# Reordering one step of an expert pipeline: the tile's rest ahead of the row work on VectorE, the GELU behind the rounding on ScalarE

### What does this kernel compute?

```python
def _peer(h, l, p):                      # per block xb of 128 tokens
    q = (xb @ wq).reshape(P, PEER_HEADS, 2, D_HALF)
    s = jnp.einsum('phcd,ckd->phck', q, sk)
    sv, si = lax.top_k(s, PEER_TOPK)
    ...                                  # 16 of the 16 x 16 sums: fv, eidx
    gate = jax.nn.softmax(fv, axis=-1)
    act = jax.nn.gelu(jnp.einsum('phkd,pd->phk', eu[eidx], xb), approximate=False)
    return jnp.einsum('phk,phkd->pd', gate * act, ev[eidx])
```

### What does the change do?

VectorE: within a step, the rest of tile e + 4, the coefficients' rest and the last gate of a stage now stand ahead of the rows. The table `RESTS_AT`, which put the rests of tiles 80, 81 and 83 after steps 78, 79 and 81, and those of 84 and 85 after 81, is gone: each rest stands in step e - 4. ScalarE: within a step the GELU stands after the coefficient copies and the rounding. The order of the loads is the same.

```diff
-RESTS_AT, _at = {e: [] for e in range(N_START, SEQ_TILES)}, 0
-for _e in range(N_START + SPLIT, SEQ_TILES):
-    if KIND[_e] == "D":
-        _at = max(_at, _e - 2 if KIND[_e - RING] == "N" else _e - SPLIT)
-        RESTS_AT[_at].append(_e)
...
                             act.wait_ge(tile_used, val(i, 4, E0 + e + 1 + SPLIT))
-                            if stage.what[k] == "u":
-                                act.activation(... bank[(6, 5)[n % 2]][:, 0:TL], ACT.Gelu)\
-                                   .then_inc(gelu_done, 1)
-                                n += 1
                             if k in own and not last:
                                 coef_hi(i + 1, k)
                             if k in whole and not last:
                                 coef_copy(i + 1, k)
                             target = after if last else stage.kind
                             if target is not None and target[k] != "N":
                                 round_tile(l, e + SPLIT, it=i)
+                            if stage.what[k] == "u":
+                                act.activation(... bank[(6, 5)[n % 2]][:, 0:TL], ACT.Gelu)\
+                                   .then_inc(gelu_done, 1)
+                                n += 1
...
+                            if e + SPLIT < SEQ_TILES and KIND[e + SPLIT] == "D":
+                                rest(e + SPLIT)
+                            if k in split_v(stage) and i + 1 < stage.bodies:
+                                coef_lo(at, i + 1, k)
+                            if i == stage.bodies - 1 and k == 3 and stage.gq is not None:
+                                gate(g - 1)
                             for _ in range(stage.rows[k]):
                                 take_row(row)
                                 row += 1
-                            if i == stage.bodies - 1 and k == 3 and stage.gq is not None:
-                                gate(g - 1)
-                            if k in split_v(stage) and i + 1 < stage.bodies:
-                                coef_lo(at, i + 1, k)
-                            for x in RESTS_AT[e]:
-                                rest(x)
```

More of the change, by code:

```diff
@@ L1006, in body @@
                             act.wait_ge(tile_used, val(i, 4, E0 + e + 1 + SPLIT))
-                            if stage.what[k] == "u":
-                                act.activation(buf4[:, stage.uq % 2, bass.ds(val(i, stage.n_u, stage.u0 + n), 1), :]
-                                               .rearrange("p o t -> p (o t)"), bank[(6, 5)[n % 2]][:, 0:TL], ACT.Gelu)\
-                                   .then_inc(gelu_done, 1)
-                                n += 1
                             if k in own and not last:
@@ L1018, in body @@
                                 round_tile(l, e + SPLIT, it=i)
+                            if stage.what[k] == "u":
+                                act.activation(buf4[:, stage.uq % 2, bass.ds(val(i, stage.n_u, stage.u0 + n), 1), :]
+                                               .rearrange("p o t -> p (o t)"), bank[(6, 5)[n % 2]][:, 0:TL], ACT.Gelu)\
+                                   .then_inc(gelu_done, 1)
+                                n += 1
                     if stage.vq is not None:
```

### What did one profiled run look like?

The page is one execution under the profiler, slowest core; times in us unless marked ns, Lnnn a source line. Parts: engine busy times, 40 slices in busy tenths (PEclk is TensorE's granted clock), DMA queues, the critical chain, the costliest instruction groups (busy, mean ns, idle before and its releaser), DMA issues.

```text
span 2782.7 us, 55108 instructions
## 1 busy us (share of the span) xinstructions
PE 2531.5 (91%) x21740; PEld 1998.6 (72%) x21740; DVE 2204.3 (79%) x4401; ACT 876.6 (31%) x1447; POOL 1149.2 (41%) x699
## 2 busy tenths in 40 slices
PE   6987989899987999999889998899988999998898
PEld 4935868489976777777557554699966777775565
DVE  1625252479997999999999795389997999999987
ACT  3322222144411333333223322444302333332233
POOL 3500000067953554566334100459733454564332
PEclk8967979999999999999999999999999999999999
DMA  6333221134566999999679324335677999997786
GB/s 260 124 136 123 101 86 64 62 112 156 175 236 218 360 358 339 359 349 360 236 251 383 136 69 152 106 115 183 211 241 294 354 362 335 352 358 279 249 323 262
DMA packets 177596, 641.96 MB, mean 231 GB/s; under 512 B 20512, under 2 KB 22560, under 8 KB 177184
## 3 DMA queue, kind: packets, MB, share of 16 engines
q1 hardware_dynamic: 103712, 371.41, 38.0%
q0 software_dynamic: 73728, 268.47, 26.4%
HBM read 637.96 MB, written 1.84 MB: 230 GB/s over the span
## 4 chain that ended last, share of the span: by engine, by line
PE 47%; DVE 39%; DMA 6%; issue 3%; ACT 2%; POOL 1%; SPq 1%; ACTq 0%; DVEq 0%
PE banks L1442 12%; PE banks L1512 9%; DVE split L2032 7%; DVE rows L2051 7%; PE banks L1125 5%; DVE picks L2058 5%; DVE hot_i L2003 4%; PE banks L1383 4%; PE banks L1521 4%; PE banks L1197 3%; DVE hot_g L2013 3%; DMA ring<-in_e_v 2%; DVE gated L2025 2%; DVE hot_j L2007 2%; DMA ring<-in_w_tiles 2%
## 5 line engine op out<-in xcount | busy, mean ns | idle before, releaser
L1442 PE MATMUL banks<-h_parts,split 128*128 128x256 f32 (+1 forms) x6144 | 824.7, 293 | 11.1 <-POOL h_parts L738 9.8
L1442 PEld LDWEIGHTS banks<-h_parts,split 128*128 128x128 f32 x6144 | 787.3, 191 | 15.3 <-issue 9.1
L721 POOL TENSOR_TENSOR split<-ring,split 128x1024 fp32r<-128x1024 f32 x128 | 341.4, 2685 | 704.4 <-ACT split L793 703.9
L731 POOL DMA_INDIRECT rows<-in_e_v,row_at x256 | 374.0, 1461 | 396.4 <-DVE picks L2058 364.7
L1512 PE MATMUL banks<-split,coef_parts 128*128 128x512 f32 x1920 | 483.4, 404 | 37.7 <-DVE coef_parts L2042 37.7
L731 POOL DMA_INDIRECT rows<-in_u_rows,row_at x256 | 348.9, 1363 | 402.3 <-DVE dots L2051 382.4
L793 ACT ACTIVATE split<-ring 128x1024 fp32r<-128x1024 f32 x416 | 436.0, 1049 | 80.2 <-DMA ring<-in_e_u 40.5
L1512 PEld LDWEIGHTS banks<-split,coef_parts 128*128 128x128 f32 x1920 | 361.0, 193 | 119.7 <-DVE coef_parts L2042 40.1
L2032 DVE TENSOR_TENSOR split<-ring,split 128x1024 fp32r<-128x1024 f32 x288 | 352.9, 1226 | 29.2 <-ACT split L793 28.6
L1521 PE MATMUL banks<-ring,coef_whole 128*128 128x512 f32 x768 | 348.3, 596 | 11.1 <-DMA ring<-in_e_v 11.0
L2058 DVE SCALAR_TENSOR_TENSOR picks<-rows,row_gate,picks 128x1024 f32<-128x1024 f32 x252 | 317.2, 1276 | 2.2 <-DMA rows<-in_e_v,row_at 2.2
(11 more groups left out here) (281 smaller groups left out, 2802.9 us busy)
## 6 DMA issues: line engine op xcount, KB each, us to landing
ring<-in_e_u SPq DMA_DIRECT2D x256, 512.0 KB, 5.5
ring<-in_e_v SPq DMA_DIRECT2D x256, 512.0 KB, 4.8
ring<-in_w_tiles SPq DMA_DIRECT2D x167, 512.0 KB, 4.4
arena<-in_w_tiles SPq DMA_DIRECT2D x9, 512.0 KB, 16.5
rows<-in_u_rows,row_at POOLq DMA_INDIRECT x256, 7.2
rows<-in_e_v,row_at POOLq DMA_INDIRECT x256, 6.2
smallm<-in_w_tiles SPq DMA_DIRECT2D x4, 512.0 KB, 9.0
x_sb<-in_x_t SPq DMA_DIRECT2D x2, 768.0 KB, 6.7
```

The source lines that it names most:

```text
L721: pool.tensor_tensor(split[:, (2 * p_ + 1) * D:(2 * p_ + 2) * D], ring[:, r * D:(r + 1) * D], split[:, 2 * p_ * D:(2 * p_ + 1) * D].bitcas ...
L731: pool.indirect_dma_start(row_slot(n), None, table, bass.IndirectOffsetOnAxis(ap=row_at[:, s:s + 1], axis=0))\
L1442: mm = pe.matmul(out, part(e, x, c * P, (c + 1) * P), hp4[:, y, c, t0:], start=(c == 0 and x == 0 and y == 0), stop=(c == DC - 1 and x == 1))
```

### How fast was the old version?

| | |
|---|---|
| Time, median of 3 runs | 2778.35 us (2774.04 to 2784.59) |
| Profiled execution | 2784.59 us, span 2782.7 us |
| TensorE matmul busy | 2531.5 us (91%) |
| VectorE busy | 2204.3 us (79%) |
| ScalarE busy | 876.6 us (31%) |
| GpSimd busy | 1149.2 us (41%) |
| Chain that ended last | TensorE 47%, VectorE 39%, DMA 6% |

### What was predicted before the run?

The prediction took VectorE and TensorE, in lockstep in the expert stages, as the bound. Terms of +36, +35, +12 and +3 us sum to 86, taken as 78 for overlap: 2856 us, likely range 2825 to 2884 us.

### Faster or slower?

The kernel now needs 3.5% more time.

The changed kernel takes 2879.17 us (median of four, 2870.89 to 2879.84) beside 2781.32 us of the kernel before (median of four, 2774.04 to 2784.59): 97.9 us more, a ratio of 1.0349 with a 95% interval of 1.0319 to 1.0379. Both execute the same 55108 instructions and move the same bytes, and VectorE is as busy as before (2201.5 us against 2204.3 us). What grew is waiting.

What follows compares the result with a forecast made beforehand.

Steps and rivals of the forecast that it cites:

- VectorE and TensorE in lockstep: Expert stages: token products wait for VectorE's gates, its rests for TensorE and ScalarE's rounding; rests reached too early stop both.
- End of the first stage: Tiles 80, 81, 83 stall VectorE 24 us; most of TensorE's 12.23 us bubble goes; slower matmuls about 6 us; +36 us.
- Fourth stage: Step 3's rest waits 2.15 us instead of 0.53, another step adds about 0.6: +2.2 us a body, 16 bodies, +35 us.
- Other stage ends: Coefficients wait behind the row at the remaining stage ends: about +2.5 us at four, +1 at two, +12 us.
- second and third stages: Waits there only move VectorE's lag, and VectorE's own work stays the limit: +3 us for all.
- The allowance for overlap: Over the whole kernel, the terms' sum of 86 us was taken as 78 us because waits overlap.
- The way to a faster kernel: Earlier rests free ring slots, loads start earlier, the 12.23 us bubble goes in both layers: about 2755 us; faster 0.05.

### Why was the prediction right, and where a term was too small?

The change took no work away and made the kernel 97.9 us slower, 2879.17 us; forecast were 2856 us, 2825 to 2884 us. In what follows a rest is what VectorE computes of a tile once ScalarE has rounded it, and a body is four steps of a stage.

The main cause: VectorE does its work in the order of the program, and in two steps of each body of the fourth stage it now came to the rest of a tile about 2 us before the tile was rounded, with the row work that used to fill this wait now behind it. The gates that TensorE needs next stand behind that, so a body went from 17.00 to 20.47 us, 53.6 us over both layers. With the rows put back ahead of the rests in this stage alone the kernel took 2838.5 us, so 41.8 us came back. The second cause is the end of the first stage: three rests asked for before their tiles were loaded, 29.3 us by the traces. With the old steps of these rests put back the kernel took 2851.46 us, so 28.8 us came back.

- **VectorE and TensorE in lockstep, VectorE's waits passed on to TensorE.** Right. VectorE's waits for rounded tiles went from 28.6 to 169.3 us, TensorE's waits for gates from 75.8 to 147.0 us, at the same busy time of VectorE.
- **End of the first stage, forecast +36 us for three stalls of VectorE, less a bubble of 12.23 us in which TensorE idled before.** Near in size, 29.3 us, and right on the stalls: three of 8.0 us were forecast and 7.09, 8.66 and 6.96 us measured in the first layer. The bubble was right only in part. It was to go because the loads behind it start earlier. They do not: the last tile's rounding starts 41.9 us after the gates of step 76, the first step of that stage's last body, where it started 31.0 us after them. Ahead of the next stage's first product TensorE idles for 7.28 us, 6.55 us of it ahead of four matmuls of zeros and 0.73 us behind them, in place of 12.46 us. In the whole stretch of the first layer TensorE's idle time grew by 10.2 us (forecast 12), and its matmuls took 4.1 us longer (forecast 6): the up projection behind a gap of 8.54 us took 5.05 us in place of 3.70 us.
- **Fourth stage, forecast +2.2 us a body, +35 us.** The mechanism was right, the term too small: 3.47 us a body, 53.6 us in all. For the rest of step 3 the wait was forecast at 2.15 us and measured at 2.07 us. For that of step 1 about 0.6 us was forecast, and 1.87 us measured. The forecast left out that TensorE's product behind the longer gap can be slower than the 2.97 to 3.02 us of the steady state. It took 4.21 us: TensorE had been idle 2.94 us and ran at a granted clock of 0.67 over the 4.7 us that followed, a mix of its two levels (1.2 and 2.4 GHz), where the body before the change ran at 1.00. VectorE's rest waits for this very product, so the wait grew with it, and TensorE's next gap too, 2.27 us where it is 1.06 us in the run told of below, in which the product took 2.97 us. Behind the first gap of the same 2.94 us in this stage, in each layer, the product took 2.99 us, the rest of step 1 waited 0.61 us, and the body took 19.3 and 19.4 us, near the 19.2 us that the forecast gives. With 8 matmuls of zeros a body added in the gap the granted clock of the whole body was 1.00, the product took 2.97 us, the wait was 0.59 us and the body 19.2 us. The kernel took 2859.25 us, 18.8 us less over the kernel before than without them, about what the term had missed (53.6 less 35 us). By the Trainium skill, "TensorE: Matmul & The Clock Gate", Part 1: The HAM clock gate, the throttled state is the default and activity releases it; the runs with and without the added matmuls agree. The forecast had counted this effect at the end of the first stage and left it out here.
- **Other stage ends +12 us, second and third stages +3 us.** Too much: 9.2 us in all. The second and third stages, with the stage ends in them, grew by only 1.1 and 2.4 us over both layers: with gates in every second step VectorE lags behind TensorE, and its rests are ready when it reaches them. A stall of 6.02 us at the head of the third stage took the place of waits of 3.65 and 0.52 us there. Of the 5.7 us of the fifth stage a part is the clock again: its first 24 value matmuls take 8.3 us in place of 5.7 us, at a granted clock of 0.66 in place of 1.00.
- **The allowance for overlap.** The sum of the terms was 86 us and was cut to 78 us because waits might overlap. No run shows such an overlap: with both causes put back 77.5 us came back, against 70.6 us for the two single runs. The cut moved the forecast the wrong way.
- **The way to a faster kernel, earlier ring slots and loads.** The effect is there but small: TensorE's idle time for whole-tile loads fell from 11.0 to 0.1 us, and the bubble did not go by it.
- **ScalarE's half.** Moving the GELU behind the rounding, alone, gave 2787.08 us against 2782.45 us, a ratio of 1.0016 (1.0001 to 1.0031). That it cost nearly nothing was not spelt out in the forecast. TensorE does wait for the later GELU, once a layer at the end of the first stage, 12.1 us in all, but the bubble behind it shrinks from 12.23 to 5.06 us in the first layer.

What stays open: with both causes put back the kernel took 2802.89 us, 20.4 us over the kernel before. By its trace the fourth stage takes 14.9 us more than before, both layers together, and three of seven bodies of its first layer ran at a granted clock of 0.82 to 0.91. No run took this remainder apart.

### What carries over to other kernels?

On VectorE, which works in the order of the program in every trace here, put work that is ready between the moment an operand is requested and the moment it is used: an operation that is moved ahead of ready work gains nothing if its input comes later than its turn, and everything behind it pays. To price such a move, take from the timeline when its input becomes ready and when the engine would come to it, stage by stage, since the same swap costs 3.5 us a body in one stage and next to nothing in another. Where the wait lengthens an idle gap of TensorE, price the product behind the gap at both speeds that the trace shows, above all when the next wait hangs on this product. The length of the gap alone did not tell which it was: behind gaps of 2.94 us the same product took 2.99 us or 4.2 us.

### What did the runs show of the hardware?

In the fourth stage of the changed kernel TensorE came back slower behind an idle gap of 2.94 us (a granted clock of 0.67 over the next 4.7 us, 12 matmuls in 4.21 us), in six of the seven bodies of a layer that have this gap; behind the first such gap of each layer they took 2.99 us. A gap of one length gave both speeds elsewhere too. Behind 2.82 us at the head of the fifth stage the first 24 value matmuls took 5.74 us in the kernel before (granted clock 1.00), and 8.51 us in the second layer of the kernel with the GELU alone moved (0.65):

```profile
2668.88 5.74 PE L1512 MATMUL banks<-split,coef_parts 128*128 128x512 f32 x24 [2.82 <-DVE coef_parts L2042]
```

```profile
2672.27 8.51 PE L1512 MATMUL banks<-split,coef_parts 128*128 128x512 f32 x24 [2.82 <-DVE coef_parts L2042]
```

Work that computes nothing can pay: 8 matmuls of zeros a body, 128 in all, made the changed kernel 18.8 us faster.
